# Sample attention: the queries of a unit as a 128 by 128 block with zeros off its diagonal

### Which function is being tuned?

```python
qg = qb.reshape(B, blk, N_KV_HEADS, N_GROUPS, HEAD_DIM)          # 4 KV heads, 4 query heads for each, 64 dims
logits = jnp.einsum('btkgd,btskd->btkgs', qg, kg, preferred_element_type=F32) * scale
logits = jnp.where(valid[:, :, None, None, :], logits, -jnp.inf)
p = jax.nn.softmax(logits, axis=-1).astype(vg.dtype)
o = jnp.einsum('btkgs,btskd->btkgd', p, vg)
```

### Which lines change?

The tile of queries gets a second index for the half of the partitions. GpSimd clears it once at the start of the phase and then writes only the two diagonal blocks, by two copies of 64 partitions for a unit in place of one of 128. TensorE takes all 128 rows and 128 columns as weights and makes one f32 product for a chunk in place of two.

```diff
-    q_u = take("as_q_u", [P, 2, GROUP, DEC_T])
+    q_u = take("as_q_u", [P, 2, 2, GROUP, DEC_T])
...
         def _(pool):
+            pool.memset(q_u[:, :, :, :, :], 0.0).then_inc(q_cleared, 1)
+            pool.wait_ge(q_cleared, 1)
             pool.wait_ge(consts_in, 32)
...
                     hold(pool, qk_done, (b * 2 + (p - 1)) * NCHK, tick["pool"])
-                    pool.tensor_copy(q_u[:, p], q[:, GROUP * p:GROUP * (p + 1), :].rearrange("p g (b t) -> p g b t", t=DEC_T)[:, :, b, :])\
-                        .then_inc(q_set, 1)
+                    for half in range(2):
+                        rows = slice(half * HEAD_D, (half + 1) * HEAD_D)
+                        src = q[rows, GROUP * p:GROUP * (p + 1), :].rearrange("p g (b t) -> p g b t", t=DEC_T)[:, :, b, :]
+                        pool.tensor_copy(q_u[rows, p, half], src).then_inc(q_set, 1)
...
                 if c == 0:
-                    pe.wait_ge(q_set, u + 1)
+                    pe.wait_ge(q_set, 2 * (u + 1))
...
                 pe.matmul(out[:, 0:e - a], rows_of[:, b, :], mask_s[:, a:e], start=True, stop=False)
-                for half in range(2):
-                    rows = slice(half * HEAD_D, (half + 1) * HEAD_D)
-                    rhs = keys[rows, p, a:e] if c < NCHK - 1 else k_sb[rows, p, T_PROMPT:T]
-                    i = pe.matmul(out[rows, 0:e - a], q_u[rows, p].rearrange("p g t -> p (g t)"), rhs, start=False, stop=True)
-                i.then_inc(qk_done, 1)
+                rhs = keys[:, p, a:e] if c < NCHK - 1 else k_sb[:, p, T_PROMPT:T]
+                pe.matmul(out[:, 0:e - a], q_u[:, p].rearrange("p h g t -> p (h g t)"), rhs, start=False, stop=True).then_inc(qk_done, 1)
```

More of the change, by code:

```diff
@@ L2393, in attend_sample_phase @@
             sem("as_" + n) for n in ("q_set", "qk_done", "read", "exped", "turned", "turned_out", "pv_done", "o_out", "o_turned", "o_copied"))
-        maxed, x_back = sem("as_maxed"), sem("as_x_back")
+        maxed, x_back, q_cleared = sem("as_maxed"), sem("as_x_back"), sem("as_q_cleared")
         block = ctx.enter_context(nc.Block())
```

### Where does the old version spend its time?

The page is one execution under the profiler, slowest core; times in us unless marked ns, Lnnn a source line. Parts: engine busy times, 40 slices in busy tenths (PEclk is TensorE's granted clock), DMA queues, the critical chain, the costliest instruction groups (busy, mean ns, idle before and its releaser), DMA issues. The chain is left out here.

```text
span 3705.3 us, 50524 instructions
## 1 busy us (share of the span) xinstructions
PE 3475.8 (94%) x19780; PEld 3081.9 (83%) x19780; DVE 2123.1 (57%) x3935; ACT 1170.8 (32%) x1961; POOL 238.5 (6%) x349
## 2 busy tenths in 40 slices
PE   5999999998999999999788977899989999999997
PEld 4898899987999999999762973454579999999996
DVE  5466665565545555556688666763334545555556
ACT  4233333334111111113236757673433111111112
POOL 3000000001000000002000011000001000000001
PEclk8899999998999999999858987899999999999998
DMA  2111111110111111112002220004421111111111
GB/s 92 35 41 36 41 41 36 37 40 26 40 40 46 46 40 41 40 40 106 21 1 91 78 73 19 12 32 159 171 103 43 40 40 45 41 46 41 41 40 65
DMA packets 57360, 191.70 MB, mean 52 GB/s; under 512 B 7017, under 2 KB 23409, under 8 KB 52529
## 3 DMA queue, kind: packets, MB, share of 16 engines
q1 hardware_dynamic: 52992, 167.89, 13.7%
q0 software_dynamic: 4144, 20.71, 1.5%
HBM read 166.64 MB, written 21.93 MB: 51 GB/s over the span
## 5 line engine op out<-in xcount | busy, mean ns | idle before, releaser
L292 PE MATMUL ff1lin<-ff1h_hi,ff1w_hi 128*128 128x384 f32 x1056 | 354.7, 336 | 7.3 <-DVE ff1w_lo L286 6.0
L292 PE MATMUL ff0lin<-ff0h_hi,ff0w_hi 128*128 128x384 f32 x1056 | 353.8, 335 | 4.4 <-DVE ff0w_lo L286 4.4
L294 PE MATMUL ff1lin<-ff1h_hi,ff1w_lo 128*128 128x384 f32 x1056 | 353.9, 335 | 0.0
L293 PE MATMUL ff1lin<-ff1h_lo,ff1w_hi 128*128 128x384 f32 x1056 | 353.9, 335 | 0.0
L293 PE MATMUL ff0lin<-ff0h_lo,ff0w_hi 128*128 128x384 f32 x1056 | 353.3, 335 | 0.0
L294 PE MATMUL ff0lin<-ff0h_hi,ff0w_lo 128*128 128x384 f32 x1056 | 353.2, 334 | 0.0
L292 PE MATMUL hg_lin<-hg_h_hi,hg_w_hi 128*128 128x384 f32 x768 | 271.4, 353 | 15.8 <-POOL hg_h_lo L165 14.4
L293 PE MATMUL hg_lin<-hg_h_lo,hg_w_hi 128*128 128x384 f32 x768 | 264.0, 344 | 0.0
L294 PE MATMUL hg_lin<-hg_h_hi,hg_w_lo 128*128 128x384 f32 x768 | 263.8, 344 | 0.0
L292 PEld LDWEIGHTS ff1lin<-ff1h_hi,ff1w_hi 128*128 128x128 f32 x1056 | 199.1, 189 | 9.3 <-DVE ff1w_lo L286 6.6
L292 PEld LDWEIGHTS ff0lin<-ff0h_hi,ff0w_hi 128*128 128x128 f32 x1056 | 198.7, 188 | 4.8 <-DVE ff0w_lo L286 4.7
(11 more groups left out here) (429 smaller groups left out, 7685.7 us busy)
## 6 DMA issues: line engine op xcount, KB each, us to landing
ff_raw<-in_weights SPq DMA_DIRECT2D x132, 512.0 KB, 3.5
hg_raw<-in_weights SPq DMA_DIRECT2D x40, 512.0 KB, 3.5
as_keys<-in_cache_k SPq DMA_DIRECT2D x16, 1024.0 KB, 4.9
as_vals<-in_cache_v SPq DMA_DIRECT2D x8, 2048.0 KB, 10.1
se_keys<-in_cache_ki SPq DMA_DIRECT2D x8, 1024.0 KB, 4.9
pb_raw<-in_weights SPq DMA_DIRECT2D x12, 512.0 KB, 3.5
x<-in_x SPq DMA_DIRECT2D x3, 1536.0 KB, 8.5
x_keep<-x POOLq DMA_DIRECT2D x1, 4608.0 KB, 18.3
```

What stands on the lines that cost most here:

```text
L292: pe.matmul(out, w_hi, x_hi, start=start, stop=False)
L293: pe.matmul(out, w_hi, x_lo, start=False, stop=False)
L294: return pe.matmul(out, w_lo, x_hi, start=False, stop=stop)
```

### How long did it take before?

| | |
|---|---|
| median of 3 runs | 3704.69 us (3702.85 to 3707.26) |
| span of the profiled execution | 3705.3 us |
| TensorE busy over the span | 3475.8 us (94%) |
| sample attention, from its first product to the last scores | about 2521 to 2703 us |
| TensorE busy from 2532 to 2700 us | 168.0 of 168.0 us, granted clock 1.00 |
| VectorE, ScalarE busy in the same stretch | 60.4 us, 68.8 us |
| keys, values of a stream | 2 x 1024 KB and 2048 KB, 4.9 us and 10.1 us from issue to landing |
| DMA in the same stretch | 51% of the engines' time, 198 GB/s |

### What was expected?

Sample attention was taken as bound by TensorE, busy throughout. Long chunks -12.8 us, short chunks -2.4 and the start +0.8 sum to -14.4 us: likeliest 3690 us, 8 in 10 between 3682 and 3701.

### What happened to the run time?

Change in run time: -0.63%.

| | before | after |
|---|---|---|
| median | 3704.74 us (3702.85 to 3707.26, 4 runs) | 3682.52 us (3679.48 to 3683.64, 4 runs) |
| ratio, 95% interval | | 0.9937 (0.9923 to 0.9951) |
| span of the profiled execution | 3705.3 us | 3681.5 us |
| from the last step before the phase to the phase's last product | 195.6 us | 173.6 us |
| one unit in the steady stretch | 11.87 us | 10.39 us |

By the medians the kernel is 22.2 us faster, 0.60%; the ratio, worked out over all runs, gives 0.63%. The phase alone is 22.1 us shorter: from the start of VectorE's last step of the attention before it to TensorE's last transpose of an output, 2519.64 to 2715.27 us before and 2519.15 to 2692.72 us after. The two profiled spans differ by 23.8 us; the other 1.7 us lie ahead of the phase (0.5) and behind it (1.2), and runs of one kernel differ by up to 4.4 us. So the gain is looked for in the phase alone.

The account below looks back on a forecast made before the run.

Parts of the forecast that it names:

- The streaming isn't halved, since the quarters already run side by side: Score product on TensorE: the two quarter products already overlap, four records taking 1.07 us, so one full product doesn't halve streaming.
- The full product itself is 0.05 us shorter: Score product of a 512-column chunk: records of 1.02 us in place of 1.07, 0.05 us a chunk, 4 us in all.
- On the way into the score 0.08 us of weight load come free: From mask product to score: the score's weight load, exposed before, would lie under the product before, saving an estimated 0.08 us.
- On the way out, from the score to the transposes, 0.07 us: From score to transposes: the same exposed weight load (0.06 to 0.1 us) would go, saving an estimated 0.07 us.
- 0.15 us a short chunk: Each of the 16 chunks of 128 columns on TensorE would save 0.15 us, 2.4 us in all.
- 0.8 us for the clear and the second copy at the start: Added clear and second copy, about 0.24 us each: only the first unit waits for them, costing 0.8 us.
- Keys and values still arrive in time at 10.9 us a unit: Transfers of keys and values (4.9 + 4.9 + 10.1 us a stream, against two units) would still fit at 10.9 us a unit.
- The strongest case for a slower kernel: 128 by 128 f32 weights load slower and stay exposed, 0.15 us more a chunk, about 3717 us; slower given 0.04.

### Why the prediction had the direction and the mechanism right and the size wrong

The main cause of the 22.2 us is the change of tile shape on TensorE, which the changed kernel no longer makes. The products ahead of and behind each score have the full 128 by 128 shape, and a score on quarters made TensorE change its shape twice a chunk; each such round trip cost about 0.30 us. Three runs show it. With four records a chunk as before, but all of the full shape, the kernel took 3683.8 us, where the changed kernel took 3682.5. With the old quarter products put in pairs, so that 32 of 80 round trips (16 units of five chunks) fell away and every instruction stayed, it took 3697.15 us against 3706.56 us, 9.4 us or 0.29 us a round trip. With the zeros in place but the product cut into two halves of the array's columns it took 3707.06 us, like the kernel before with 3706.56. The Trainium skill says in TensorEngine Tiling (Array Packing), Key Properties, that changing the tiling mode drains TensorE. The traces agree so far as they show it: at both changes the weight load starts with its own product, where between full products it led by up to 0.43 us. How much of the 0.30 us is draining and how much the late load, no run separates.

The forecast was 3690 us, 14.4 us less than before; 3682.5 us were measured, at the very edge of the stated range of 3682 to 3701, and the ratio of 0.9937, applied to the 3704.69 us that the forecast started from, gives 3681.4 us, just outside it. Point by point:

- *The streaming isn't halved, since the quarters already run side by side.* Right: where two quarter scores stood in a row, the second added 0.85 us to the first, and the full product takes 0.86.
- *The full product itself is 0.05 us shorter (1.07 against 1.02 us for its records).* Wrong in kind: by that same 0.85 against 0.86 us the two stream alike. The 0.05 us belong to the change of shape.
- *On the way into the score 0.08 us of weight load come free.* 0.10 us did (0.31 to 0.21 us from mask to score).
- *On the way out, from the score to the transposes, 0.07 us.* This is the step that failed: the term was too small. Together with the 0.05 us it made 0.12 us; measured were 0.15 us from score to transposes (1.01 to 0.86) and 0.05 us from transposes to mask (0.49 to 0.44), 0.20 us in all. So 0.20 us a long chunk was forecast and 0.30 came.
- *0.15 us a short chunk.* 0.24 us came: 0.68 us from mask to mask before, 0.44 after.
- *What follows the first chunk of a unit wasn't priced apart.* There the value products come after the score instead of transposes, and their 32 records went from 3.67 to 3.57 us, 0.10 us where the transposes gave 0.05.
- *0.8 us for the clear and the second copy at the start.* 0.64 us, once.
- *Keys and values still arrive in time at 10.9 us a unit.* They do at 10.39 us: in the steady stretch TensorE waits for no transfer.

A unit gains 1.48 us (11.87 to 10.39), where the forecast had 0.95 us (four long chunks and a short one). Of the 0.53 us between them the way out of the four long chunks, the value products behind one of them included, makes about 0.37, the short chunk 0.09 and the way in 0.08. Sixteen units would gain 23.7 us; the 0.64 us at the start and smaller gains in the first and the last units, where scores and transposes don't alternate, leave the 22.1 us by which the phase is shorter.

The error was one of reading. The prediction compared the extents of records, 1.07 and 1.02 us. But a record's modelled end lies behind the start of the next product: by 0.16 us after a full score (2594.93 against 2594.77 in the changed kernel), and by only 0.06 us after the quarters (2605.01 against 2604.95 before). The extents show the 0.05 us and hide the other 0.10. The distance from a start to the next product's start was there before the change, 1.01 us for the quarters, and so was the pace of the full product, 0.86 us for 512 columns in f32, where two of them stand in a row:

```profile
182.49 1.02 PE L836 MATMUL hg_rec<-hg_o_work,c_ones_v 128*128 128x512 f32 x2
183.35 1.02 PE L837 MATMUL hg_rec<-hg_o_work,c_ones_v 128*128 128x512 f32 x2
```

That difference, 0.15 us, stands where the forecast had 0.12, and the transposes' 0.49 us, against the 0.43 us that four of them took behind the value products, a full shape too, was the rest.

The strongest case for a slower kernel, full-shape weight loads that stay exposed (about 3717 us), didn't come: those loads take 190 ns against 130, but the first starts 0.21 us ahead of its product.

### What carries over to other kernels?

Where products of part of the array stand between full ones, price them from start to next start: here the change of shape was paid between the starts, and record lengths hid two thirds of what the way from the score to the transposes cost (0.10 of 0.15 us). Where the parts already ran side by side on the diagonal, padding the weights with zeros to the full shape cost no streaming (0.86 us either way) and saved the change. Where padding isn't possible, products of one shape can be put in a row, which here gave back 0.30 us for each pair. Cutting each full product into two was no loss here (3683.8 against 3682.5 us), with records of 0.38 us and weight loads of 0.19 us; shorter records weren't tried.

### What did the runs show of the hardware?

The price was the same for the two shapes tried: quarters of 64 by 64 and column halves of 128 by 64 gave the same three distances (0.31 us from mask to score, 1.01 from score to transposes, 0.49 from transposes to the next mask; 0.21, 0.86 and 0.44 with the full shape throughout). And the price didn't come from the number of records or loads: four full records of 256 columns (0.38 us each, with a load of 0.19 us each) took the 0.86 us of two of 512 columns.
